# A hybrid decoder layer on one core: output projection by token chunks, norms on token rows, expert lists by one-hot products

## What was changed

- The order of the weight blocks: twelve of the later sixteen conditioning blocks go behind the four last branch blocks, three each, and four behind the output projection. Their results are spread over the token rows by a product with a selecting matrix (`ada_spread`, `row_pieces`) and no longer kept as feature columns.
- The output projection takes token chunks as the stationary operand and gives token rows, the 32 sample tokens first by partial products over four column groups. Both layer norms work on rows with `bn_stats`; the rows of the first are transposed for the router product, between the projection's blocks.
- The expert lists come from products of one-hot matrices (positions against blocks times token number) and not from ten indirect stores and a read.
- At the end, the combined rows are weighted on ScalarE, added on VectorE, multiplied by the gate on GpSimd, normed as rows, and stored by chunks.
- At the start, the first four blocks go to a place of their own, so that eight are requested at once; the history loads are requested later; the gate products start on each modulated tile.
- Experts 1 and 2 are loaded from the end of the gates on, expert 0 after the last conditioning block.

```diff
-N_ADA, N_ADA_FIRST = 24, 8
+N_ADA, N_ADA_FIRST, N_ADA_LAST = 24, 8, 20
+
+
+def ada_beside(i):
+
+    return range(N_ADA_FIRST + 3 * i, N_ADA_FIRST + 3 * i + 3)
...
-         + [x for n, i in enumerate(QKV) for x in [("qkvo", i)] + [("ada", N_ADA_FIRST + k) for k in ada_beside(n)]]
-         + FILL + [("br1", i) for i in range(4)] + [("out", i) for i in range(4)])
+         + [("qkvo", i) for i in QKV] + FILL
+         + [x for i in range(4) for x in [("br1", i)] + [("ada", n) for n in ada_beside(i)]]
+         + [("out", i) for i in range(4)] + [("ada", n) for n in range(N_ADA_LAST, N_ADA)])
...
-            for b in range(RING, NBLOCKS):
-                sp.wait_ge(group_done, GROUPS[b - RING + 1])
+            def weight_block(b):
+                if b >= 2 * RING:
+                    sp.wait_ge(group_done, GROUPS[b - RING + 1])
                 sp.dma_start(ring[:, b % RING, :], wstream[b]).then_inc(w_loaded[b % RING], 16)
 
-
-            sp.wait_ge(group_done, GROUPS[NBLOCKS])
+            for b in range(RING, AT["ada", N_ADA_LAST]):
+                weight_block(b)
...
-            expert_block(0)
-            sp.wait_ge(ln_done, KT)
+            sp.wait_ge(ml_stdone, NS + 1)
+            sp.wait_ge(gate_used, 24)
             for b in range(1, NBUF):
                 expert_block(b)
+            for b in range(AT["ada", N_ADA_LAST], NBLOCKS):
+                weight_block(b)
+            sp.wait_ge(group_done, GROUPS[NBLOCKS])
+            expert_block(0)
...
+            pool.wait_ge(group_done, GROUPS[N_ADA_FIRST - 1])
             pool.dma_start(hist, conv0).then_inc(conv_in_loaded, 16)
             pool.dma_start(phist, pool0).then_inc(phist_loaded, 16)
...
-            for c, (t0, L) in enumerate(CHUNKS):
-                pool.wait_ge(u2r_ready, c + 1)
+            pool.wait_ge(ml_out, NS + 4)
...
+            pool.wait_ge(group_done, done("gate1", 3))
+            pool.dma_start(res[4], xrows[TP:NT, :]).then_inc(xr_loaded, 16)
+            pool.dma_start(uf[:, 0:4096].rearrange("p (c d) -> p c d", c=4),
+                           xrows[0:TP, :].rearrange("(c p) d -> p c d", c=4)).then_inc(xr_loaded, 16)
+
+            for n, c in enumerate(TURN):
+                t0, L = CHUNKS[c]
+                if n == 4:
+                    pool.wait_ge(group_done, done("out", 3))
...
+                    pool.dma_start(rows_s[3], rowv[0:32, 3, :]).then_inc(rows2_loaded, 16)
+                    pool.dma_start(mf[:, 2048:4096], rowv[:, 6:8, :].rearrange("p a d -> p (a d)")).then_inc(rows2_loaded, 16)
+                pool.wait_ge(u2_ready, n + 1)
                 pool.dma_start(u2rows[t0:t0 + L, :], u2r[c][0:L, :]).then_inc(u2_stored, 16)
-            pool.wait_ge(pos_ready, 1)
-            pool.wait_ge(list_zeroed, 16)
-            for c, (t0, L) in enumerate(CHUNKS):
-                for k in range(2):
-                    pool.indirect_dma_start(slots, bass.IndirectOffsetOnAxis(ap=ridx[0:L, 24 + 5 * k + c:25 + 5 * k + c], axis=0),
-                                            ridx[0:L, 40 + c:41 + c], None).then_inc(list_written, 16)
-            pool.wait_ge(list_written, 16 * 10)
-            pool.dma_start(ridx[:, 0:NB], slots.rearrange("(p b) o -> p (b o)", b=NB)).then_inc(list_loaded, 16)
-            pool.wait_ge(list_loaded, 16)
             pool.wait_ge(u2_stored, 16 * 5)
...
+            def rows_back(c):
+                L = CHUNKS[c][1]
                 for k in range(2):
                     pool.indirect_dma_start(BK[c][k][0:L, :], None, yrows,
-                                            bass.IndirectOffsetOnAxis(ap=ridx[0:L, 24 + 5 * k + c:25 + 5 * k + c], axis=0)
+                                            bass.IndirectOffsetOnAxis(ap=ridx[0:L, 24 + 2 * c + k:25 + 2 * c + k], axis=0)
                                             ).then_inc(back_got[c], 16)
+
+            def gated(c):
+                L = CHUNKS[c][1]
+                a = BK[c][0][0:L, :]
+                pool.wait_ge(cmb_b, c + 1)
+                g_.tensor_tensor(a, a, (rows_s if c == 4 else rows_p)[3][0:L, :], ALU.mult).then_inc(cmb_g, 1)
+
+            pool.wait_ge(row_used, 16)
+            for c in range(5):
+                rows_back(c)
+                if c >= 2:
+                    gated(c - 2)
...
+            def ada_spread(n):
+
+                pe.wait_ge(ada_rows, n + 1)
+                if N_ADA_FIRST + 2 <= n < N_ADA_LAST:
+                    pe.wait_ge(row_used, n - N_ADA_FIRST - 1)
+                bank = 6 + n % 2 if n < N_ADA_LAST else (7, 0, 1, 3)[n - N_ADA_LAST]
+                mm(PS[:, bank, 0:256], cc("selp"), arow2[:, n % 2, :], start=True, stop=True)
+                mm(PS[0:32, bank, 256:512], cc("sels"), arow2[:, n % 2, :], start=True, stop=True).then_inc(ada_psum, 1)
...
             ada_fold(N_ADA_FIRST - 1)
 
 
-            pe.wait_ge(u_ready, 1)
             pe.wait_ge(rows_in_loaded, 64)
-            for h in range(2):
-                for kt in range(KT):
+            for kt in range(KT):
+                pe.wait_ge(u_ready, kt + 1)
+                for h in range(2):
                     last = mm(PS[0:68, 4 + h, 0:HALF], wg[:, kt, :], uT[:, kt, h * HALF:(h + 1) * HALF],
                               start=kt == 0, stop=kt == KT - 1)
             last.then_inc(gates_psum, 1)
...
             pe.wait_ge(ml_out, NS + 4)
             for i in range(4):
                 dense_block("br1", i, proj[:, 0:8, :])
+                for n in ada_beside(i):
+                    ada_block(n)
+                    if n > N_ADA_FIRST:
+                        ada_spread(n - 1)
+            ada_spread(N_ADA_LAST - 1)
             pe.wait_ge(gate_used, 24)
...
+            def out_sample():
+
+                for i in range(4):
+                    b = AT["out", i]
+                    wait_block(b)
+                    for r in range(2):
+                        for j in range(4):
+                            kt = 2 * j + r
+                            last = mm(PS[32 * j:32 * j + 32, 4 + i // 2, i % 2 * 256:i % 2 * 256 + 256], merged[:, kt, TP:NT],
+                                      ring[:, b % RING, kt * 256:(kt + 1) * 256], start=r == 0, stop=r == 1,
+                                      tile_position=(0, 32 * j))
+                last.then_inc(out_part, 1)
+
+            def out_fold():
+                pe.wait_ge(out_copied, 1)
+                pe.wait_ge(row_used, N_ADA_LAST - N_ADA_FIRST)
+                for n in range(2):
+                    last = mm(PS[0:32, 6 + n, :], cc("fold"), part[:, n * 512:(n + 1) * 512], start=True, stop=True)
+                last.then_inc(out_psum, 1)
+
+            def out_block(c, i):
+
+                b, t0 = AT["out", i], CHUNKS[c][0]
+                if c >= 2 and i == 0:
+                    pe.wait_ge(out_used, c)
...
-            for i in range(4):
-                dense_block("out", i, merged)
-                if i:
-                    mean_tile(0, 2 * i - 2, proj)
...
+                    last = mm(PS[:, 2 * (c % 2) + i // 2, i % 2 * 256:i % 2 * 256 + 256], merged[:, kt, t0:t0 + P],
+                              ring[:, b % RING, kt * 256:(kt + 1) * 256], start=kt == 0, stop=kt == KT - 1)
+                if c == 3:
+                    last.then_inc(group_done, 2)
+                elif i == 3:
+                    last.then_inc(out_psum, 1)
+
+            def u2_T(n):
+                c, L = TURN[n], CHUNKS[TURN[n]][1]
+                pe.wait_ge(u2_ready, n + 1)
+                if n:
+                    pe.wait_ge(u2T_copied, n)
+                if n == 4:
+                    pe.wait_ge(ada_rows, N_ADA_LAST + 2)
+                for kt in range(KT):
+                    last = nc.tensor.transpose(banks(4, 2)[:, kt * P:kt * P + L], u2r[c][0:L, kt * P:(kt + 1) * P], ident[0:L, 0:L])
+                last.then_inc(u2T_psum, 1)
...
+            out_sample()
+            out_block(0, 0)
+            out_fold()
+            for i in range(1, 4):
+                out_block(0, i)
+            out_block(1, 0)
+            u2_T(0)
+            out_block(1, 1)
+            logits(0)
+            out_block(1, 2)
+            u2_T(1)
+            out_block(1, 3)
+            logits(1)
+            for c in (2, 3):
+                for i in range(3):
+                    out_block(c, i)
+                u2_T(c)
+                out_block(c, 3)
+                logits(c)
+            ada_block(N_ADA_LAST)
+            ada_block(N_ADA_LAST + 1)
+            ada_spread(N_ADA_LAST)
+            ada_spread(N_ADA_LAST + 1)
+            u2_T(4)
+            logits(4)
+            ada_block(N_ADA_LAST + 2)
+            ada_spread(N_ADA_LAST + 2)
 
             pe.wait_ge(ohs_ready, 1)
-            for c, (t0, L) in enumerate(CHUNKS):
-                for k in range(c + 1):
-                    mm(PS[0:L, 4, c * NE:(c + 1) * NE], (one if k < c else cc("mask"))[:, 0:L], rt[:, k, 96:112],
-                       start=k == 0, stop=k == c)
-            for k in range(5):
```

(199 more changed lines are left out.)

256 lines of the change are left out of this document (91 added, 165 removed).

## The program it belongs to

```python
def ada_mod(c, w, b):
    m = c @ w + b
    shift, scale, gate = jnp.split(m, 3, axis=-1)
    return shift[:, None], scale[:, None], gate[:, None]
...
def decoder_layer(x, c, states, pool_valid, lw):
    shift, scale, gate = ada_mod(c, lw['w_ada_mix'], lw['b_ada_mix'])
    mix, new_states = token_mixers(x * (1 + scale) + shift, states, pool_valid, lw)
    x = layer_norm(ALPHA * x + (1 + gate) * mix, lw['ln1_g'], lw['ln1_b'])
    shift, scale, gate = ada_mod(c, lw['w_ada_ffn'], lw['b_ada_ffn'])
    ffn = hier_moe(x * (1 + scale) + shift, lw)
    x = layer_norm(ALPHA * x + (1 + gate) * ffn, lw['ln2_g'], lw['ln2_b'])
    return x, new_states
```

## The kernel as it stood

| what | before |
|---|---|
| median of 3 runs (lowest, highest) | 1523.9 us (1521.95, 1524.35) |
| the profiled execution: its time, its span | 1523.84 us, 1522.0 us |
| busy: PE, PEld, DVE, ACT, POOL | 91%, 67%, 32%, 17%, 10% of the span |
| mean granted TensorE clock | 0.964 of full speed |
| PE busy, 1180 to 1240 us | 33.8 of 60 us |
| PE busy, 1460 to 1522 us | 27.3 of 62 us |
| chain that ended last | PE 84%, DMA 6%, DVE 5%, ACT 2% |

### One profiled run, no edit

One profiled execution on the slowest core, in us unless ns is written; L12 is line 12 of the kernel. 1 busy time (PEld: TensorE's weight loads), 2 busy tenths in 40 slices (PEclk: granted clock), 3 DMA queues, 4 the chain that ended last, 5 costly groups with the idle time before them and its releaser, 6 DMA issues.

```text
span 1522.0 us, 15558 instructions
## 1 busy us (share of the span) xinstructions
PE 1392.1 (91%) x6421; PEld 1022.4 (67%) x6421; DVE 488.2 (32%) x989; ACT 264.5 (17%) x371; POOL 146.9 (10%) x197
## 2 busy tenths in 40 slices
PE   5899899999999999999999999999999628999954
PEld 2688688878778777777888856667878324444433
DVE  0636415544353000003544533332211620111136
ACT  1122111121111010103222212221000411221113
POOL 1000005850000000000000010000000031000030
PEclk9999999999999999998999999999999958999977
DMA  9512211101432244333111154332120344999841
GB/s 390 205 56 84 61 56 59 57 30 56 180 139 111 111 156 176 139 111 111 44 41 56 55 187 135 124 139 84 59 111 1 140 168 135 360 346 344 303 147 59
DMA packets 30404, 202.44 MB, mean 133 GB/s; under 512 B 3896, under 2 KB 4280, under 8 KB 16248
## 3 DMA queue, kind: packets, MB, share of 16 engines
q1 hardware_dynamic: 17568, 148.86, 26.8%
q0 software_dynamic: 12768, 52.61, 9.7%
HBM read 169.80 MB, written 32.02 MB: 133 GB/s over the span
## 4 chain that ended last, share of the span: by engine, by line
PE 84%; DMA 6%; DVE 5%; ACT 2%; issue 1%; POOL 1%; SPq 0%; POOLq 0%; DVEq 0%; ACTq 0%
PE PS L546 56%; PE PS L1020 6%; PE PS L1038 3%; PE PS L927 2%; DMA ring<-in_wexp 2%; PE PS L575 2%; DMA proj<-in_wexp 2%; DMA ring<-in_wstream 1%; PE PS L653 1%; PE PS L585 1%; PE PS L961 1%; PE PS L663 1%; PE PS L864 1%; PE PS L692 1%; PE PS L854 1%
## 5 line engine op out<-in xcount | busy, mean ns | idle before, releaser
L546 PE MATMUL PS<-uT,ring 128*128 128x272 f32 x2688 | 650.1, 398 | 7.1 <-ACT proj L1151 6.8
L546 PEld LDWEIGHTS PS<-uT,ring 128*128 128x128 f32 x2688 | 504.5, 191 | 133.1 <-issue 27.0
L546 PE MATMUL PS<-proj,ring 128*128 128x272 f32 x768 | 180.8, 393 | 0.0
L546 PEld LDWEIGHTS PS<-proj,ring 128*128 128x128 f32 x768 | 144.9, 190 | 31.4 <-issue 2.0
L1394 DVE TENSOR_TENSOR adaM<-PS,V 128x144 f32<-128x144 f32 (+1 forms) x2 | 0.5, 270 | 238.9 <-PE PS L585 238.9
L1020 PE MATMUL PS<-proj,work 128*128 128x512 f32 x160 | 70.7, 595 | 2.5 <-DMA proj<-in_wexp 2.4
L546 PE MATMUL PS<-merged,ring 128*128 128x272 f32 x256 | 59.3, 393 | 1.8 <-DVE merged L1515 1.8
L546 PEld LDWEIGHTS PS<-merged,ring 128*128 128x128 f32 x256 | 48.6, 190 | 12.1 <-DVE merged L1515 2.2
L1020 PEld LDWEIGHTS PS<-proj,work 128*128 128x128 f32 x160 | 29.6, 190 | 36.9 <-issue 35.0
L1928 DVE TENSOR_TENSOR work<-work,PS 128x256 f32<-128x256 f32 x16 | 6.7, 421 | 144.0 <-ACT work L1354 144.0
L575 PE MATMUL PS<-ring,cTs 128*32 128x256 f32 x384 | 32.6, 468 | 17.0 <-DMA ring<-in_wstream 17.0
(11 more groups left out here) (407 smaller groups left out, 1420.5 us busy)
## 6 DMA issues: line engine op xcount, KB each, us to landing
ring<-in_wstream SPq DMA_DIRECT2D x83, 1024.0 KB, 5.2
proj<-in_wexp SPq DMA_DIRECT2D x10, 3072.0 KB, 12.9
ring<-in_wexp SPq DMA_DIRECT2D x6, 3072.0 KB, 12.6
expert_rows<-proj SPq DMA_DIRECT2D x16, 512.0 KB, 13.2
proj<-in_caug POOLq DMA_DIRECT2D x10, 514.0 KB, 5.3
out_cm_s<-proj POOLq DMA_DIRECT2D x10, 514.0 KB, 4.1
expert_rows<-proj POOLq DMA_DIRECT2D x1, 4096.0 KB, 13.3
proj<-in_ssd POOLq DMA_DIRECT2D x4, 1024.0 KB, 11.4
```

The lines of the kernel that those rows point to most:

```text
L546: last = mm(acc(mi)[:, h, :], wblk(b % RING, kt, mi), rhs[:, kt, h * HALF:(h + 1) * HALF], start=kt == 0, stop=kt == KT - 1)
```

## Measured

Change in run time: -2.8%.

The kernel takes 1479.1 us (median, 1478.1 to 1480.3) where it took 1523.2 us: a ratio of 0.9717, 95% interval 0.9700 to 0.9734. It is faster by 44 us; 54 us were forecast, and the time lies inside the range.

A forecast was written before the change was run, and what follows sets the result against it. TensorE was taken to set the pace until the first layer norm, then, around the experts, chains of VectorE, GpSimd and DMA work. Terms 5 + 11 + 28 + 12 - 2 = 54 us saved gave 1470 us, range 1452 to 1490.

The forecast's parts named there:

- the stretch from the output projection to the first expert: Projection's end to first expert's rows, 76 us before: 39 us would remain and the projection grow by 9, saving 28 us.
- the tail: Last store of expert rows to the end: 60 us would become 47, counted as 12 us saved.
- deferred row passes: Row passes on VectorE put off until before the first hidden product: may cost 2 us.
- the 9 that I counted: Output projection: row transposes, router products and sample rows enter it, mean products leave; 9 us longer.
- not 39: Behind the projection: last chunk's norm, its router product, routing, one-hot list and one gather remain, about 39 us.
- no longer queuing behind transposes: Behind the projection: expert counts no longer queue behind transposes, one reason given for only about 39 us remaining.
- The head: Kernel start: gate products begin after the first modulated tile, about 4 us, plus perhaps 1 from eight requests; 5 us.
- eight early requests: Kernel start: eight weight requests in flight may give 1 us more.
- The conditioning term: Conditioning blocks: four go behind the output projection, where TensorE waits for routing; 4 x 2.8 = 11 us saved.
- only move: Twelve of sixteen conditioning blocks only move to other TensorE time, with no saving counted.
- the sentence on how the change could lose: Strongest way to slower: expert 0's weights land late, GpSimd's row multiplies and VectorE slow each other in tail; 1530 us.
- the 35 counted: Tail: five chunks of about five VectorE passes of 1.3 us, 7 us per chunk with statistics, 35 us.

## Afterwards

### Why the forecast of 1470 us came out at 1479

The main cause of the gain is the stretch from the output projection to the first expert: 142.9 us before, 115.8 after, 27.1 of the 43.6 us by which the profiled spans differ. It was forecast at 28 us, and the mechanism held. The first norm no longer runs over all tokens behind the projection: only the last chunk's does, and the router results are read 14.3 us behind the projection, not 30.4. With one more chunk's norm held back until the projection had ended, this took 24.8 us, and the kernel 1491.2 us and not 1479.1. At 10.5 us for each chunk held back, all four prompt chunks behind the projection would take some 46 us (an estimate, 14.3 + 3 x 10.5), more than the 30.4 of the kernel before; so the layout in rows is not by itself the gain. The expert list by one-hot products saves its share: with the ten indirect stores and the read put back, the first gather landed 8.8 us later, and the kernel took 1489.8 us.

The forecast added up 5 us at the start, 11 for conditioning, 28 for this stretch and 12 for the tail, less 2 for deferred row passes: 54. The spans give 5.1, 7.1, 27.1 and 2.7, and 1.6 more in the experts' stage, where TensorE's waits for expert weights fell from 5.3 to 3.7 us.

Two errors inside the 28 us nearly cancelled. The projection grew by 5.8 us and not by the 9 that I counted, although 2.4 of the 5.8 are waits for two of its weight blocks that I had not foreseen; weights of two experts were being loaded at that time, but whether this held the blocks up was not tried. Behind the projection 43.6 us remained and not 39. Of these 4.6 us, 3 come from the clock, which the forecast did not name. Behind the projection TensorE worked in pieces between waits (busy 12.2 of the first 15 us, then 13.4 of 29), and its granted clock was 0.75 of 2.4 GHz in the first 15 us and 0.50, the level of 1.2 GHz, in the 29 us after: eight transposes of the last chunk took 1.93 us where an earlier chunk's took 0.87, and its router product 3.60 where it took 1.69, both on the path.

The expert counts came 8.4 us sooner, counted from the router results. I had put this down to their no longer queuing behind transposes. In the two traces that is 4.0 of the 8.4: before, the count products began 4.1 us behind the one-hots that they read, and after at once. Another 3.3 lie in the products themselves (from the first of them to VectorE's reading, 4.6 us for forty and 1.2 for four), and 1.0 in the routing passes ahead of them, where a table load of ScalarE, 1.28 us, is no longer waited for. The queue by itself was worth less: with it alone taken away in the kernel before, the time was 1520.4 us against 1521.4, no difference that can be told from none, because the forty count products then ran at a granted clock of 0.50 and took 7.4 us where they had taken 4.3. Fewer products with the old order were not tried alone.

The head was forecast at 5 us and gave 5.1, in part by luck. The gate products that start on single tiles brought 4.1, as forecast. But the 1 us that I gave to eight early requests did not come from them: with the waits of the requests put back, no product ahead of the gates moved. What brought the other 1.0 is open. With the requests and the wait for all tiles put back together, the kernel took 1483.8 us, a ratio of 0.9757 against 0.9717.

The conditioning term was mis-sized: 11 us forecast, 7.1 measured for everything between the gate products and the projection. Two of its steps failed. The first is the price: I took a block and its fold from the start of the kernel, 2.8 us. Where the blocks were removed, between the q, k, v and o projections, the chain of the kernel before has

```profile
517.08 1.00 PE PS L575 x16
518.08 0.54 PE PS L585 x4
```

1.5 us, so that four blocks are worth 6.2 us and not 11. The second is that the other twelve "only move": beside the last branch products they cost 24.0 us, about 2 each and not 1.5, since the spreading products take more than the fold. The stage that lost all sixteen became 26.6 us shorter. The four behind the projection did stay off the path; TensorE waited for VectorE behind them, 1.7, 4.1 and 4.3 us.

The remaining 4.5 of the 7.1 us are luck, for the forecast does not name them: the scans became that much shorter. In the kernel before, their first products run at a low granted clock, right behind the last folds and a wait of 1.3 us; in the kernel after, where those blocks are gone, it is 1.00. The window of the kernel before, then the same eight products before and after:

```profile
690.00:700.00 10.00, 10.00 (x36) 8.40 (x36) 2.01 (x5) 2.29 (x3) 0.00 (x0) 0.54 0.46 179
```

```profile
691.75 2.00 PE PS L826 x8
```

```profile
659.15 1.08 PE PS L883 x8
```

The first part of the scans takes 15.0 us before (689.8 to 704.8) and 10.6 after (658.1 to 668.7), and the rest of the stage 352.3 and 352.2 us. Without these 4.5 us the conditioning term would have been 2.6.

The tail is the large miss: 12 us forecast (its own 60 less 47 is 13), 2.7 measured; it took 56.9 us, not 47. The step that failed is the overlap. I had put GpSimd's multiplication of the combined rows by the gate rows beside VectorE's work as if it were free, and named their slowing each other only in the sentence on how the change could lose. VectorE stands for 6.6 us while GpSimd multiplies: with the multiplication left out, the time from VectorE's last copy of expert rows to the end was 52.9 us and not 59.5, and the kernel took 1472.5 us; with the multiplication kept but its result awaited by nobody, four VectorE passes still took 2.6 to 3.3 us where they take 1.2 to 1.3 alone, that time was 59.5 us again, and the kernel took 1479.8. So the wait for the result has no part in it that shows. The rest of the miss lies at the two ends, for which I had counted 12 us together: the first residual pass began 13.5 us behind the last store of expert rows, and the last store of results landed 2.4 us behind VectorE's last pass. Between the two ends it took 41.0 us, and 34.4 without the standing, as the 35 counted.

The Trainium skill, SBUF — State Buffer, section "Who interferes with whom", says that a VectorE instruction with two inputs in SBUF contends with a GpSimd instruction that reads SBUF, that the ports they share are an exclusive lock on which the order of issue decides who blocks, and that a VectorE instruction with at most one SBUF input, outside the 2-port modes, does not contend. The trace agrees on all three: a pass with two row inputs that began 0.15 us behind GpSimd's start (1449.91 us) ended 1.08 us behind GpSimd's end (1452.10), nearly as if it had begun only then; and the second of two statistics passes, with one input, ran beside the multiplication that began at 1437.09 us, and the two took 1.42 us, as they did without one.

The 2 us that I set aside for deferred row passes were not needed: in the kernel after, VectorE's first hidden product waited 2.0 us for ScalarE's result (until 1235.7 us). That is all their slack: where one more chunk was normed late, VectorE was still on them at 1242.6 us, and they were in the chain.

### What to carry to other kernels

Price an instruction from a row of the stage where it will run: here one conditioning block cost 2.8 us at the start and 1.5 in the middle, and eight transposes 0.87 us at a granted clock of 1.00 and 1.93 behind the projection, where TensorE worked between waits and the clock fell. Cutting the norm along the projection's output order left only its last piece behind the projection; here that was worth more (16.1 us until the router results) than any of the moved work. Work given to GpSimd was not free for VectorE where both read rows from SBUF: before handing a two-input pass over, count the time that VectorE's own two-input passes will stand (1.3 to 2.0 us here in each pass that began beside a multiplication of 2.3 to 2.8 us). And look for what a term gains by chance: 4.5 of the 7.1 us of the conditioning term were a clock that nobody had planned for.

### What the runs showed of the hardware

- The conditioning products of one block took 1.86 us in the first 40 us and 1.00 us later, with a granted clock of 1.00 shown in both stretches. No run here explains it.
- In the kernel before, the granted clock was 0.54 from 690 to 700 us, in a stretch where TensorE was busy throughout, right behind the last conditioning folds and a wait of 1.3 us. In the kernel after, where those blocks are gone and the wait is 0.7 us, it was 1.00 at the same place in the program, and the same products took 10.6 us and not 15.0. Which of the two, the folds or the length of the wait, lowered it was not tried.
- Taking transposes from in front of the counts lowered the granted clock for the counts, from 0.69 to 0.50: here, work that seemed to be in the way had kept the rate up.
- GpSimd's gather issues seem to suffer too: of the last four in the tail, beside VectorE's passes and between multiplications, two took 2.00 and 1.70 us (the others 0.94 and 1.19), where the six before them took 0.94 each. In the kernel before, the last four took 1.08 to 1.71 us beside VectorE's passes. This was not tried alone.
